# An expert layer's value products: 24 of 256 columns per tile in place of 12 of 512

### What does this kernel compute?

```python
PEER_HEADS, PEER_KEYS, PEER_EXPERTS, PEER_TOPK = 8, 128, 128 * 128, 16
def retrieve_chunk(xc):                       # 128 tokens
    ...                                       # top 16 experts of each head: expert, scores top_s
    g = jax.nn.softmax(top_s, axis=-1)
    u = jnp.take(expert_u, expert, axis=0)
    act = jax.nn.gelu(jnp.einsum('thkd,td->thk', u, xc).astype(jnp.float32), approximate=False)
    w = (g * act).astype(xc.dtype)
    return jnp.einsum('thk,thkd->td', w, jnp.take(expert_v, expert, axis=0))
```

### What was edited?

The loop over two halves of 512 columns becomes one over four quarters of 256. Two quarters share a PSUM bank, one at column 0 and one at column 256, and only the first of them carries the `start` flag. Order, operands and sums are otherwise the same.

```diff
                         for c in range(TT):
-                            for half in range(2):
-                                ins_ = pe.matmul(ms[:, 2 * c + half, :], wts[:, s_ % 3, b_, c * P:(c + 1) * P],
-                                                 v_[:, half * 512:(half + 1) * 512], start=s_ == 0 and pass_ == 0,
+                            for quarter_ in range(4):
+                                bank_, at = 2 * c + quarter_ // 2, quarter_ % 2 * 256
+                                ins_ = pe.matmul(ms[:, bank_, at:at + 256], wts[:, s_ % 3, b_, c * P:(c + 1) * P],
+                                                 v_[:, quarter_ * 256:(quarter_ + 1) * 256],
+                                                 start=s_ == 0 and pass_ == 0 and quarter_ % 2 == 0,
                                                  stop=s_ == KEYS - 1 and pass_ == 2, skip_group_check=True)
                     ins_.then_inc(sem("tiles_used"), 1)
```

### What does the profiler show before the change?

One profiled execution on the slowest core, in us unless ns is written; L12 is line 12 of the kernel. 1 busy time (PEld: TensorE's weight loads), 2 busy tenths in 40 slices (PEclk: granted clock), 3 DMA queues, 4 the chain that ended last, 5 costly groups with the idle time before them and its releaser, 6 DMA issues.

```text
span 2556.0 us, 47107 instructions
## 1 busy us (share of the span) xinstructions
PE 2467.2 (97%) x18074; PEld 2285.6 (89%) x18074; DVE 1823.4 (71%) x3372; ACT 1242.9 (49%) x2142; POOL 1230.2 (48%) x525
## 2 busy tenths in 40 slices
PE   7999899989899999999999999999999999999999
PEld 7998899879799999998888888889999999888887
DVE  6757674467739899996766765662996999655555
ACT  6344443455554544444444455555554444444544
POOL 5547587655569977670000004445997677100000
PEclk8999899999899999999999998999999999999999
DMA  5334586743356655447778763334665555566664
GB/s 170 134 91 157 215 311 230 275 138 107 111 158 200 194 167 156 154 155 247 256 256 262 251 210 100 100 107 148 192 185 174 155 156 157 176 193 191 190 193 145
DMA packets 126062, 457.93 MB, mean 179 GB/s; under 512 B 13984, under 2 KB 15392, under 8 KB 125600
## 3 DMA queue, kind: packets, MB, share of 16 engines
q1 hardware_dynamic: 125424, 450.73, 55.7%
q10 hardware_dynamic: 432, 4.33, 0.4%
HBM read 453.95 MB, written 1.05 MB: 178 GB/s over the span
## 4 chain that ended last, share of the span: by engine, by line
PE 84%; DVE 9%; ACT 2%; issue 2%; DMA 2%; POOL 1%; SPq 0%; DVEq 0%; POOLq 0%; ACTq 0%
PE mm L1311 28%; PE ms L1351 27%; PE mm L829 17%; PE ms L1332 3%; DVE hs L1986 1%; DVE work L1986 1%; PE ms L836 1%; POOL low L1929 1%; DVE scratch L1986 1%; PE ms L844 1%; DVE mm L1980 1%; PE mm L997 1%; DMA ring<-w_ffn_down 1%; PE mm L836 1%; ACT high L1549 0%
## 5 line engine op out<-in xcount | busy, mean ns | idle before, releaser
L1929 POOL TENSOR_TENSOR low<-ring,high 128x1024 fp32r<-128x1024 f32 (+2 forms) x502 | 1216.4, 2435 | 947.0 <-ACT high L1549 783.4
L1794 ACT ACTIVATE high<-ring 128x1024 fp32r<-128x1024 f32 x506 | 535.8, 1059 | 355.4 <-PE ms L1351 317.2
L1311 PE MATMUL mm<-hs,high 128*128 128x256 f32 x4096 | 524.2, 281 | 3.4 <-ACT high L1549 3.4
L1351 PE MATMUL ms<-high,wts 128*128 128x512 f32 x2048 | 510.7, 392 | 0.0
L1311 PEld LDWEIGHTS mm<-hs,high 128*128 128x128 f32 x4096 | 490.3, 188 | 3.8 <-issue 3.8
L2560 DVE TENSOR_TENSOR low<-ring,high 128x1024 fp32r<-128x1024 f32 x256 | 313.4, 1225 | 248.2 <-ACT high L1794 248.1
L1351 PEld LDWEIGHTS ms<-high,wts 128*128 128x128 f32 x2048 | 384.2, 188 | 83.1
L1549 ACT ACTIVATE high<-ring 128x1024 fp32r<-128x1024 f32 (+2 forms) x252 | 258.1, 1030 | 168.1 <-PE mm L829 76.3
L829 PE MATMUL mm<-hs,high 128*128 128x256 f32 x2224 | 293.3, 286 | 8.1 <-ACT high L1549 7.2
L829 PEld LDWEIGHTS mm<-hs,high 128*128 128x128 f32 x2224 | 274.8, 193 | 13.1 <-ACT high L1549 9.2
L1351 PE MATMUL ms<-low,wts 128*128 128x512 f32 x1024 | 276.3, 392 | 3.0 <-DVE low L2560 3.0
(11 more groups left out here) (341 smaller groups left out, 3045.3 us busy)
## 6 DMA issues: line engine op xcount, KB each, us to landing
ring<-w_peer_experts SPq DMA_DIRECT2D x512, 512.0 KB, 3.7
work<-w_mod SPq DMA_DIRECT2D x48, 512.0 KB, 5.3
ring<-w_late_mods SPq DMA_DIRECT2D x48, 512.0 KB, 4.5
ring<-w_ffn_up SPq DMA_DIRECT2D x44, 512.0 KB, 5.5
ring<-w_peer_q SPq DMA_DIRECT2D x32, 512.0 KB, 3.8
ring<-w_fox_in SPq DMA_DIRECT2D x32, 512.0 KB, 3.6
ring<-w_lru_in SPq DMA_DIRECT2D x22, 512.0 KB, 3.5
ring<-w_gates SPq DMA_DIRECT2D x16, 512.0 KB, 3.5
```

Of the source, the lines that this page charges most:

```text
L1311: ins_ = pe.matmul(mm[:, s_ % BANKS, 0:T], w_[:, k * P:(k + 1) * P], hs[:, b_, k, :], start=pass_ == 0 and k == 0, stop=pass_ == 2 and k = ...
L1351: ins_ = pe.matmul(ms[:, 2 * c + half, :], wts[:, s_ % 3, b_, c * P:(c + 1) * P], v_[:, half * 512:(half + 1) * 512], start=s_ == 0 and pa ...
L1794: act.activation(high[:, (q0 + i) % CUT, :], ring[:, n_ % RAW, :], ACT.Copy) \
L1929: pool.tensor_tensor(low[0:rows, cut_slot, 0:width], ring[0:rows, raw_slot, 0:width], high[0:rows, cut_slot, 0:width].bitcast(F32), ALU.su ...
```

### What were the times without the change?

| | before |
|---|---|
| median of 3 runs | 2553.27 us (2545.8 to 2554.57) |
| span of the profiled execution | 2556.0 us |
| granted TensorE clock, mean | 0.980 |
| TensorE busy | 2467.2 us (97%), 18074 products |
| TensorE weight loads | 2285.6 us (89%), 18074 loads |
| VectorE, ScalarE, GpSimd busy | 71%, 49%, 48% |
| share of the chain that ended last, L1311 (hidden) | 28% |
| the same, L1351 (values) | 27% |

### What was predicted before the run?

TensorE's pace of products was taken to bound the kernel, per column in both forms; 256 tiles times (2.72 - 2.735) us is -4 us, no visible change, giving 2550 us, range 2542 to 2562 us.

### What happened to the run time?

Slower: a run takes 0.74% more time than it did.

The changed kernel takes 2570.11 us (median of 4 runs, 2569.34 to 2572.41) against 2552.15 us for the kernel before on the same chip (median of 4 there): ratio 1.0074, 95% interval 1.0061 to 1.0087. It is 18.0 us slower.

What follows compares the result with a forecast made beforehand.

Steps and rivals of the forecast that it cites:

- TensorE sets the end where the change acts: Both layers' value stretches: TensorE busy 83.00 of 83.00 and 347.79 of 348.00 us, so only the products' pace counts.
- What a product of 256 columns costs is seen just before, in the hidden stage: Hidden stage: one tile of 24 products takes 2.72 us, 113.3 ns a product, taken as the value stage's price after the change.
- The pace of 512 columns: Value stage before the change: 350.03 us over 128 tiles, 2.735 us a tile, 227.9 ns a product, 114.0 per 256 columns.
- weight loads "ought not to show": Value stage after the change: 188 ns loads stay overlapped, as in the hidden stage at a pace of 113 ns.
- The way to be slower that was named: Layer 0's value stretch: instruction supply or alternating bank halves hold 3072 products to 121 ns, 22 us more, 2575 us.

### Why was the prediction wrong?

The main cause of the 18 us: rows (unbroken runs) of 256-column products with a weight load each showed two lasting paces, 113.3 and 117.8 ns from start to start, and in the value stage they ran at the slower one behind the stop for the first tile's low part and, in layer 0, behind each group of 16 short products for the modulation sums. They stayed there for hundreds to thousands of products. A product of 512 columns takes 228.9 to 229.3 ns, 114.5 per 256 columns. So the split costs about 117.8 - 114.5 = 3.3 ns for each of 6144 products, 20.3 us, which is what the two value stages gained in the traces (350.03 to 360.21 us and 350.52 to 360.66 us).

For the stop it is shown by taking it away: with the first two low parts made earlier by VectorE, layer 1's value stage ran at 113.3 ns throughout, 348.17 us for all 3072 products, and layer 0's first 31 tiles too, and the kernel took 1.0011 of the time of the kernel before (2551.85 us) in place of 1.0074 (2570.11 us). For the modulation sums it is not shown in this way: the rows behind them, 7.7 us of layer 0's 10.1, were slow in every run, also where the row ahead of the first sum was fast, but no run took the sums away.

- **"TensorE sets the end where the change acts" was right.** TensorE is busy 348.00 of 348.00 us in layer 1's window after the change, at a granted clock of 1.00. No other engine and no DMA came onto the path that wasn't on it before.
- **"What a product of 256 columns costs is seen just before, in the hidden stage" is the step that failed.** The 113.3 ns were read from two late hidden tiles, were taken for the price of the form and carried over to the value stage. They were one of two paces, and the value stage ran at the other, 117.8 ns; the stop at its head, 1.51 us of idle time, was given no effect on the pace behind it. The trace of before held this one too: layer 1's first hidden piece took 142.56 us for 1208 recorded products (118.0 ns), where the changed kernel's run took 137.20 us with the same code (113.6 ns). Carried over, 117.8 ns would have given 3072 products 361.9 us a layer, and about 20 us more for the kernel.
- **The pace of 512 columns was slightly mis-sized.** 350.03 us were divided by 128 tiles, but the piece starts in the first tile's last pass and holds 1528 products: 229.1 ns, not 227.9. At the fast pace the split would gain 3072 times (229.1 - 2 x 113.3) = 7.7 us and not 4. Layer 1 had its half of that gain only in the run without the stop (348.17 us, where 1536 products at 229.1 ns are 351.9).
- **That weight loads "ought not to show" can't be called right.** Their record is 188 ns in both forms and TensorE never waits visibly, but the slow pace was seen only in rows where a load goes with every 256 columns; the wide form has half as many.
- **The way to be slower that was named had the right size and the wrong reason.** It put 22 us on 121 ns a product in layer 0 alone, by the supply of instructions under a DMA share of 0.83 or by the alternation of halves of a bank. That the size was near is luck. Both layers slowed alike, at DMA shares of 0.77 (layer 0) and 0.58 (layer 1), and with the two inner loops exchanged, so that neighbouring products have different banks and weights, layer 1's piece stayed at 360.21 us.

The profiled spans differ by 12.1 us and not by 20, since the profiled run of before was slower elsewhere: by 5.7 us in layer 1's hidden stage, 5.4 of them in that first piece, and by 3.0 us between the two expert layers' products (275.2 and 272.2 us), for a reason that stays open.

The Trainium skill's page "TensorE: Matmul & The Clock Gate", section "Back-to-back issue gap", gives N / 2.4 + 2.5 ns as the gap of a single warm product of N columns, from which an estimate of the split's price is 2.5 ns for each added product, 7.7 us for 3072. This case's traces disagree: 228.9 ns for 512 columns where that rule gives 215.8, and 113.3 or 117.8 for 256 where it gives 109.2, so that the split costs 6.7 ns in the one pace and gains 2.3 in the other. The same section's sustained 131 ns at 512 columns isn't seen either.

What stays open is why a stop in the value stage always led to the slow pace. In all runs with these operands, 28 long rows behind a stop or a modulation sum ran at 117.8 ns and the two that followed hidden rows without a stop at 113.3. The first long hidden rows also stand behind a stop, and 15 of 16 came out at the fast pace. Three changes left layer 1's value row at 117.8 to 117.9 ns: other weights and another bank for each next product (360.21 us for 3056 products), the stop put ahead of the first tile (362.07 us for 3072), and twelve bf16 products ahead of the row (359.05 us for 3048).

### What carries over to other kernels?

Before a product's price is carried from one stage to another, read it from several long rows of the stage it comes from, in more than one place: if the trace holds two paces for one form, the forecast has two branches. Where a row runs for thousands of products, a stop at its head can cost many times its length by the pace that the row restarts in (layer 1 here: 1.51 us of idle time, and 13.8 us for 3056 products at 4.5 ns), so making the first operands ready in time can be worth more than the stop. A wider product, with half as many weight loads, was not moved by such things here: 228.9 to 229.3 ns in every long row.

### What was not expected of the hardware?

- The paces are steady and lasting: 113.3 ns (272 cycles at 2.4 GHz) or 117.8 ns (about 282.7), held over up to 3072 products, through all tile borders, with TensorE not waiting and a granted clock of 1.00.
- With one operand taken from another tile, and so with other numbers in it, the same form ran at a third pace, 120.0 ns (288 cycles), in both layers.
- Twelve bf16 products ahead of a row are followed by the fast pace in the hidden stage and by the slow one in the value stage.
